# A hybrid decoder block on eight cores: elementwise work moved from VectorE to GpSimd, and the order of first-use weight pieces changed

## What was changed

- **Rope.** Before, VectorE formed `t1 = qkraw*cos`, `t2 = psum*sin` and `t1+t2`. Now GpSimd forms the first product and the sum, and VectorE only the product that reads PSUM. Temporaries alternate between `t1, t2` and `cbuf[1], cbuf[0]`.
- **Norm 1.** The four row scalings `xn1` of a chunk (128x1024 each) are done by GpSimd; `xn2` stays on VectorE.
- **Short conv.** The two small copies of carried columns (128x2) move to GpSimd.
- **`mul`.** The product of the SiLU of the gate with the value stands at the end of the step of its own `silu`, no longer at the start of the next step; the channel part has one step fewer.
- **Weight pieces.** The pieces for the third adaLN vector and `wo` are placed in chunk 0's projection and rope; those for adaLN vectors 3, 4, 5 and the first four `w_up` blocks in its attention and output projection. The `w_down` pieces come one per step among the `w_up` pieces, with two cast buffers of their own (`wd_ob`) in place of halves of `wsu`. One staging buffer fewer (`NSG` 4).
- The reloads of `wsu` for chunk 1 start in the last `val` steps of chunk 0, and the first eight reads of `wdn_bf` at its last `val` step.

```diff
-NSG = 5
+NSG = 4
...
-    yield from (("wup", j, h) for j in range(NJ) for h in range(2))
-    yield from (("wdn", j, 0) for j in range(NJ))
+    yield from (("wup", j, h) for j in range(4) for h in range(2))
+    for t in range(NJ):
+        if 0 < t < NJ - 3:
+            yield from (("wup", t + 3, h) for h in range(2))
+        yield "wdn", t, 0
...
+        if c == 0 and t >= 14:
+            yield list(pieces("ada", 2))[t - 14]
         yield None, 2.2
-    yield from staged(5, ["rope_mm", "rope_ev"], 1.8)
+    if c == 0:
+        yield "ada", 2
+        yield "gev", 0
+    k = 0
+    for st in staged(5, ["rope_mm", "rope_ev"], 1.8):
+        yield st
+        if c == 0 and st[0] is None and k < 8:
+            yield from pieces("wo", k)
+            yield from pieces("wo", k + 1)
+            k += 2
...
+    late = []
     if c == 0:
-        yield from pieces("ada", 2)
-        yield "ada", 2
-        yield "gev", 0
-    for k, st in enumerate(staged(4, ["sc", "pv", "anorm", "ayn", "atr", "aev"], 2.2)):
+        p3, p4, p5 = [list(pieces("ada", v)) for v in (3, 4, 5)]
+        w = [x for j in range(4) for x in pieces("wup", j)]
+        late = (p3 + p4[:4] + [("ada", 3)] + p4[4:] + p5[:4] + [("ada", 4), ("mod", 1)] + p5[4:] + w[:4]
+                + [("ada", 5), ("gev", 1)] + w[4:])
+    for st in staged(4, ["sc", "pv", "anorm", "ayn", "atr", "aev"], 2.2):
         yield st
-        if c == 0 and k % 4 == 3 and k < 32:
-            yield from pieces("wo", k // 4)
-    yield from staged(8, ["wo", "wo_ev"], 2.2)
+        if st[0] is None:
+            yield from late[:2]
+            late = late[2:]
+    for st in staged(8, ["wo", "wo_ev"], 2.2):
+        yield st
+        if st[0] is None:
+            yield from late[:2]
+            late = late[2:]
+    yield from late
...
-    if c == 0:
-        for i in range(4):
-            yield "tr2", i
-        for v in (3, 4):
-            yield from pieces("ada", v)
-            yield "ada", v
-        yield "mod", 1
-        for i in range(4):
-            yield "ev2", i
-        yield from pieces("ada", 5)
-        yield "ada", 5
-        yield "gev", 1
-    else:
-        yield from staged(4, ["tr2", "ev2"], 2.2)
+    yield from staged(4, ["tr2", "ev2"], 2.2)
...
-    for t in range(NJ + 3):
-        if t >= 3:
-            yield "mul", t - 3
-        if c == 0 and t + 2 < NJ:
-            yield from pieces("wup", t + 2)
+    for t in range(NJ + 2):
...
             yield "silu", t - 2
+            yield "mul", t - 2
+        if c == 0 and 0 < t < NJ - 3:
+            yield from pieces("wup", t + 3)
+        if c == 0 and t < NJ:
+            yield from pieces("wdn", t)
...
-            if c == 0 and ph == 0:
-                for jw in range(j + 4 if j else 0, min(j + 8, NJ)):
-                    yield from pieces("wdn", jw)
...
+            elif kind == "wdn" and p >= 2:
+                e.wait_ge(d_wdo[p % 2], 16 * (p // 2))
...
 # VectorE
-                    e.tensor_tensor(out=t1[:], in0=qkraw[:, i, :], in1=cosT[:], op=ALU.mult)
                     e.wait_ge(*filled(key))
-                    e.tensor_tensor(out=t2[:], in0=ps[b][:, :], in1=sinT[:], op=ALU.mult).then_inc(ps_free[b], 1)
-                    e.wait_ge(*freed(key))
-                    if i < 4:
-                        e.tensor_tensor(out=qr[:, i, :], in0=t1[:], in1=t2[:], op=ALU.add).then_inc(s_qk, 1)
...
+                    if i >= 2:
+                        e.wait_ge(s_qk, 5 * c + i - 1)
+                    e.tensor_tensor(out=(t2 if i % 2 == 0 else cbuf[0])[:], in0=ps[b][:, :], in1=sinT[:],
+                                    op=ALU.mult).then_inc(ps_free[b], 1)
...
 # GpSimd
+                elif n == "xn1":
+                    if i == 0:
+                        e.wait_ge(s_rstd[0], c + 1)
+                        if c > 0:
+                            e.wait_ge(*filled(("tr2", c - 1, 3)))
+                    e.tensor_scalar(out=xn[i], in0=xin[c % 2][:, i, :], scalar1=rs_y[:, i:i + 1],
+                                    scalar2=None, op0=ALU.mult).then_inc(s_xn[0], 1)
...
+                    e.tensor_copy(out=ub[s2][:, 0:2], in_=ucar[:, cc, :]).then_inc(s_uin, 1)
+                    e.wait_ge(*freed(("win", c, i)))
+                    e.wait_ge(s_uin, 4 * c + cc + 1)
+                    e.tensor_copy(out=ucar[:, cc, :], in_=ub[s2][:, T:T + 2]).then_inc(s_uout, 1)
+                elif n == "rope_ev":
+                    ta, tb = (t1, t2) if i % 2 == 0 else (cbuf[1], cbuf[0])
...
+                    e.tensor_tensor(out=ta[:], in0=qkraw[:, i, :], in1=cosT[:], op=ALU.mult).then_inc(s_rt, 1)
+                    e.wait_ge(s_rt, 5 * c + i + 1)
+                    e.wait_ge(*freed(("rope_mm", c, i)))
+                    if i < 4:
+                        e.tensor_tensor(out=qr[:, i, :], in0=ta[:], in1=tb[:], op=ALU.add).then_inc(s_qk, 1)
...
 # SyncE
-                    upto = min(c * NJ + i + NWU + 1, NJ * NCH) if c else 0
+                    upto = min(c * NJ + i + NWU + 1, NJ * NCH)
...
+                    if c == 0 and i == NJ - 1:
+                        for k in range(NWD):
+                            load_wd(k)
+                        issued["wd"] = NWD
```

More of the change, by code:

```diff
@@ L113, in mixer_order @@
         yield None, 1.2
-    if c == 0:
-        for i in range(4):
-            yield "tr2", i
-        for v in (3, 4):
-            yield from pieces("ada", v)
-            yield "ada", v
-        yield "mod", 1
-        for i in range(4):
-            yield "ev2", i
-        yield from pieces("ada", 5)
-        yield "ada", 5
-        yield "gev", 1
-    else:
-        yield from staged(4, ["tr2", "ev2"], 2.2)
-def ffn_order(c):
-    if c == 0:
-        yield from pieces("wup", 0)
-        yield from pieces("wup", 1)
-    for t in range(NJ + 3):
-        if t >= 3:
-            yield "mul", t - 3
-        if c == 0 and t + 2 < NJ:
-            yield from pieces("wup", t + 2)
+    yield from staged(4, ["tr2", "ev2"], 2.2)
+def ffn_order(c):
+    for t in range(NJ + 2):
         if t < NJ:
@@ L174, in schedule @@
     TF = sum(i for n, i in ffn_order(0) if n is None)
-    TM = sum(i for n, i in mixer_order(0) if n is None)
+    TM = sum(i for n, i in mixer_order(1) if n is None)
     tf = tm = 0.0
@@ L305, in build_nc @@
         stg = [sb(f"stg{i}", [128, D]) for i in range(NSG)]
+        wd_ob = [sb(f"wd_ob{i}", [128, D], BF16) for i in range(2)]
         Wo_sb = sb("Wo_sb", [128, 8, D], BF16)
@@ L383, in build_nc @@
         d_swu = [sem(f"d_wup_out{i}") for i in range(NWU)]
-        d_wdo = [sem(f"d_wdown_out{i}") for i in range(8)]
+        d_wdo = [sem(f"d_wdown_out{i}") for i in range(2)]
         d_gfin = sem("d_gfin")
@@ L405, in build_nc @@
         s_sq3 = sem("act_sq_final")
-        s_xn = sem("dve_xn")
+        s_xn = [sem("pool_xn1"), sem("dve_xn2")]
+        s_rt = sem("pool_rope")
+        s_kz0 = sem("pool_kz0")
+        s_uin = sem("pool_conv_in")
+        s_uout = sem("pool_conv_out")
         s_c0 = sem("act_conv0")
@@ L440, in build_nc @@
         unit_no = {x: u for u, x in enumerate(UNITS)}
-        def wd_half(p):
-            return wsu[(p // 2 + 2) % NWU][:, 4 * (p % 2):4 * (p % 2) + 4, :]
         def target(u):
@@ L453, in target @@
             if kind == "wdn":
-                return wd_half(p).rearrange("p k n -> p (k n)")
+                return wd_ob[p % 2][:]
             buf = wsi[p % NWI] if kind == "win" else wsu[p % NWU]
@@ L530, in _ @@
                     if i == 0:
-                        e.wait_ge(s_xn, 8 * c + (8 if n == "tr2" else 4))
+                        e.wait_ge(s_xn[n == "tr2"], 4 * (c + 1))
                     _, pb, full = start_use((n, c, i))
@@ L836, in _ @@
                         e.wait_ge(*freed(("wo", c - 1, 7)))
+                        e.wait_ge(s_qk, 5 * c)
                     e.tensor_copy(out=kf[:], in_=posi[:]).then_inc(v_seq, 1)
@@ L856, in _ @@
                                     op1=ALU.max).then_inc(s_rr, 1)
-                elif n in ("xn1", "xn2"):
-                    w = int(n == "xn2")
+                elif n == "xn2":
                     if i == 0:
[L860 to L864, removed]
+                        e.wait_ge(s_rstd[1], c + 1)
+                    e.tensor_scalar(out=xn[i], in0=xin[slot][:, i, :], scalar1=rs_y[:, 4 + i:5 + i],
+                                    scalar2=None, op0=ALU.mult).then_inc(s_xn[1], 1)
                 elif n == "win_ev" and i >= 17:
@@ L876, in _ @@
                     bc = bcol[:, i:i + 1]
-                    e.wait_ge(v_seq, nv)
-                    e.tensor_copy(out=ub[s2][:, 0:2], in_=ucar[:, cc, :])
                     e.wait_ge(*filled(key))
@@ L882, in _ @@
                         e.wait_ge(s_c0, 4 * c + cc - 1)
+                        e.wait_ge(s_uout, 4 * c + cc - 1)
+                    e.wait_ge(v_seq, nv)
                     e.scalar_tensor_tensor(out=ub[s2][:, 2:T + 2], in0=ps[b][:, :], scalar=bc, in1=xs_sb[s2][:],
```

(65 more changed lines are left out.)

## What the kernel has to compute

```python
c_act = jax.nn.silu(c)
mod = c_act @ ada_w[l] + ada_b[l]                 # six vectors: shift, scale, gate, twice
h = rms_norm(x, norm1_g[l]) * (1.0 + sc1) + sh1
proj = h @ w_in[l] + b_in[l]                      # 8 q heads, 2 kv heads, and gb, gc, xs (512 each)
q = rope(q, positions); k = rope(k, positions)
y_attn = sliding_window_attention(q, k, v, sinks) # window 128
y_conv = gc * causal_dwconv3(gb * xs, conv_w[l])
y = concat([rms_norm(y_attn, ...), rms_norm(y_conv, ...)])
x = x + g1 * (y @ w_o[l])
h = rms_norm(x, norm2_g[l]) * (1.0 + sc2) + sh2
gate, val = split(h @ w_up[l])                    # 2816 each
f = jax.nn.silu(causal_dwconv3(gate, ffn_conv_w[l], ffn_conv_b[l])) * val
x = x + g2 * (f @ w_down[l])
return rms_norm(x, final_norm_g)
```

## The kernel as it stood

| | before |
|---|---|
| time, median of 3 runs | 3614.58 us (3605.87 to 3621.99) |
| profiled execution, its own time | 3612.04 us |
| its span on the slowest core | 3610.5 us (the eight cores: 3585.5 to 3610.5) |
| TensorE (PE) busy | 2964.1 us, 82% |
| VectorE (DVE) busy | 1680.3 us, 47% |
| ScalarE (ACT) busy | 1335.6 us, 37% |
| GpSimd (POOL) busy | 423.1 us, 12% |
| mean granted TensorE clock, slowest core | 0.928 |
| bytes moved | 508.18 MB, mean 141 GB/s |
| weight stage loads | 140 pieces of 512 KB |

### One profiled run, no edit

How to read it: one execution, slowest core, us unless ns; L and a number is a source line. 1 busy time by engine, 2 the same in 40 slices (tenths; PEclk the granted TensorE clock), 3 DMA queues, 4 the chain that set the end, 5 groups by cost and what they waited for, 6 DMA issues and landing times.

```text
span 3610.5 us, 51780 instructions; the slowest of 8 cores (3585.5 to 3610.5 us)
## 1 busy us (share of the span) xinstructions
PE 2964.1 (82%) x15588; PEld 1358.6 (38%) x15588; DVE 1680.3 (47%) x2791; ACT 1335.6 (37%) x2499; POOL 423.1 (12%) x861
## 2 busy tenths in 40 slices
PE   2447468889898888989888898979888898988887
PEld 1223223434344343434434343434434343443443
DVE  1424524545354554545455454535445453545543
ACT  2213124343342534334353434434343433435331
POOL 3244111010100000000000001010010101000000
PEclk9769789999999999999999999999999999999998
DMA  7679544334242433434243443424343342434333
GB/s 225 199 235 287 199 137 149 118 131 149 94 157 92 157 116 132 143 116 142 88 161 111 138 138 122 141 77 172 105 146 124 133 147 86 167 93 155 112 123 114
DMA packets 216265, 508.18 MB, mean 141 GB/s; under 512 B 24768, under 2 KB 115392, under 8 KB 216000
## 3 DMA queue, kind: packets, MB, share of 16 engines
q1 hardware_dynamic: 199792, 445.11, 38.3%
q0 software_dynamic: 16208, 59.78, 4.4%
HBM read 449.22 MB, written 55.57 MB: 140 GB/s over the span
## 4 chain that ended last, share of the span: by engine, by line
PE 61%; DVE 12%; issue 10%; ACT 8%; DMA 6%; POOL 2%; DVEq 1%; SPq 0%; ACTq 0%; POOLq 0%
PE ps L634 25%; PE ps L649 14%; PE ps L552 11%; PE ps L618 6%; ACT sb_pT L743 2%; ACT sb_hTf L713 2%; DMA sb_stg<-ada_w 2%; DVE sb_t L912 1%; PE ps L581 1%; DVE sb_a1b L969 1%; DVE sb_fT L980 1%; DMA sb_wdn<-wdn_bf 1%; DMA sb_stg<-w_up_l 1%; PE ps L584 1%; ACT sb_cbuf L683 1%
## 5 line engine op out<-in xcount | busy, mean ns | idle before, releaser
L634 PE MATMUL ps<-sb_hTf,sb_wsu 128*128 128x512 bf16 x5632 | 1327.3, 391 | 251.8 <-ACT sb_hTf L713 138.8
L634 PEld LDWEIGHTS ps<-sb_hTf,sb_wsu 128*128 128x128 bf16 x5632 | 554.2, 100 | 962.1 <-issue 373.3
L649 PE MATMUL ps<-sb_wdn,sb_fT 128*128 128x512 bf16 x2816 | 670.1, 393 | 101.0 <-DMA sb_wdn<-wdn_bf 74.0
L969 DVE SCALAR_TENSOR_TENSOR sb_a1b<-ps,sb_fcw,sb_a1b 128x511 f32<-128x511 f32 x352 | 263.2, 748 | 560.4 <-ACT sb_gcar L771 560.1
L552 PE MATMUL ps<-sb_hTm,sb_wsi 128*128 128x512 bf16 x2176 | 498.4, 382 | 23.3 <-DMA sb_wsi<-ws_bf 12.7
L649 PEld LDWEIGHTS ps<-sb_wdn,sb_fT 128*128 128x128 bf16 x2816 | 281.4, 101 | 462.5 <-issue 166.5
L767 ACT ACTIVATE sb_a1b<-ps,sb_fcb,sb_fcw 128x512 f32<-128x512 f32 x352 | 272.5, 774 | 337.2 <-PE ps L634 323.0
L552 PEld LDWEIGHTS ps<-sb_hTm,sb_wsi 128*128 128x128 bf16 x2176 | 213.5, 98 | 286.5 <-issue 35.1
L973 DVE SCALAR_TENSOR_TENSOR sb_a1b<-ps,sb_fcw,sb_a1b 128x510 f32<-128x510 f32 x352 | 263.5, 749 | 37.9 <-DVE sb_a1b L969 1.4
L1034 POOL TENSOR_TENSOR sb_a1b<-sb_a1b,sb_gfix 128x2 f32<-128x2 f32 x330 | 79.6, 241 | 1519.8 <-DVE sb_a1b L973 1519.8
L777 ACT ACTIVATE sb_a1b<-sb_a1b 128x512 f32<-128x512 f32 x352 | 223.0, 633 | 61.1 <-POOL sb_a1b L1034 58.4
(11 more groups left out here) (116 smaller groups left out, 2320.5 us busy)
## 6 DMA issues: line engine op xcount, KB each, us to landing
sb_wsu<-ws_bf SPq DMA_DIRECT2D x330, 512.0 KB, 3.5
sb_wdn<-wdn_bf SPq DMA_DIRECT2D x704, 128.0 KB, 2.2
sb_wsi<-ws_bf SPq DMA_DIRECT2D x135, 512.0 KB, 4.4
sb_xin<-x SPq DMA_DIRECT2D x32, 1024.0 KB, 7.2
out<-sb_xin POOLq DMA_DIRECT2D x32, 1024.0 KB, 5.3
sb_stg<-ada_w SPq DMA_DIRECT2D x48, 512.0 KB, 7.3
sb_stg<-w_up_l SPq DMA_DIRECT2D x44, 512.0 KB, 11.0
ws_bf<-sb_wsu POOLq DMA_DIRECT2D x22, 512.0 KB, 9.0
```

The costliest lines, as they stand in the source:

```text
L634: ins = e.matmul(p[:, :], lhsT=wsu[k % NWU][:, kc, off:off + 128], rhs=hTf[:, kc, :], start=kc == 0, stop=kc == 7)
L649: ins = e.matmul(ps[tt][:, :], lhsT=fT[:, j, tt * 128:(tt + 1) * 128], rhs=wdn[k % NWD], start=j == 0, stop=j == NJ - 1)
L969: e.scalar_tensor_tensor(out=a1[:, 1:T], in0=ps[b][:, 0:T - 1], scalar=fcw[:, i * 3 + 1:i * 3 + 2], in1=a1[:, 1:T], op0=ALU.mult, op1=ALU. ...
```

## A guess before measuring

The weights' first passage was taken to bound the kernel until about 550 us, then TensorE in list order; gains of 40 and 55 us (about 95) first and 7 us afterwards gave 3515 us, range 3455 to 3590 us.

## On the chip

New time over old: 1.0252, so slower.

| | before | after |
|---|---|---|
| median | 3618.28 us | 3710.47 us |
| profiled execution, its own time | 3612.04 us | 3701.34 us |
| span of the profiled execution, slowest core | 3610.5 us | 3699.5 us |
| first row of the final norm, chunk 0 | 559.5 us | 546.4 us |
| last row of the final norm, chunk 15 | 3597.7 us | 3688.0 us |

The change is slower: ratio to the kernel before 1.0252, 95% interval 1.0184 to 1.032. The forecast was 3515 us. (Medians of this and of later runs can include executions with a die at a lower clock; the ratios leave these out, so the comparisons go by the ratios and by the profiled executions.)

The account below looks back on a forecast made before the run.

Parts of the forecast that it names:

- 95 us won in the first chunk's weight loading: First regime, until about 550 us: 40 us from chunk 0's attention plus 55 us at `dn`, about 95 us gained.
- 7 us in the chunks after it: Second regime, TensorE in list order with short waits: 0.5 us per chunk gained, 7 us in all.
- the price of the scaling, and its missing term: GpSimd called slower from its 128x1024 cast at 1.08 us; no term in the sum for norm 1's scalings.
- The rival that was named, rope on GpSimd: GpSimd's rope, ahead of gate conv fix-ups, delays SiLU and scores 8 us per chunk, 120 us: 3640 us; slower chance 0.07.
- 40 us from filling the idle DMA time of chunk 0's attention: Chunk 0's attention: 16.8 MB of pieces moved into idle DMA time, about 51 us of transfer, 40 us gained.
- 55 us from `dn` no longer waiting for w_down: Chunk 0's `dn`: its 74.0 us wait for w_down goes, the gate loop carries three pieces per step, 55 us gained.
- the loop's transfers: Chunk 0's gate loop: about 60 MB at 300 GB/s, 200 us, about as long as channel part plus chunk 1's mixer.
- VectorE's relief is worth little in the steady chunks: Later chunks: VectorE loses rope, norm 1 and copy operations but is half idle; 0.5 us per chunk gained.
- the wait of the gate and value matmuls on norm 2's result (`hTf`): Later chunks: TensorE's largest wait on VectorE, 101.8/12 = 8.5 us per chunk, on norm 2's chain, stays.
- Two counts: Per chunk: VectorE loses 10 operations of rope, and TensorE's waits on VectorE are 7 us.

## Looking back

### Why the prediction was wrong

The forecast was 3515 us, 95 us won in the first chunk's weight loading and 7 us in the chunks after it. Measured was 3710 us, a ratio of 1.0252 to the kernel before.

**The main cause is norm 1's row scalings on GpSimd.** A 128x1024 scaling from float32 to bf16 takes 2.84 us there and 0.75 us on VectorE. Four follow each other, 11.4 us against 3.0, and TensorE's transposes of norm 1 wait for the last. TensorE works its list in order, so with them everything behind waits, the channel part of the chunk before too. With these scalings alone put back on VectorE the changed kernel took 3573.1 us, a ratio of 0.9855 (0.9755 to 0.9956); with them alone moved to GpSimd the kernel before took 3739.5 us, 1.0321 (1.0235 to 1.0407). With two of the four on each engine the changed kernel took a ratio of 0.9957 (0.9942 to 0.9972): the loss follows the length of GpSimd's chain.

Where the time goes is seen between the first and the last final norm. The changed kernel needs 3141.6 us for this stretch, and 3029.0 with the scalings back on VectorE, 112.6 less. TensorE's waits for the scalings, then its busy time over the stretch (us, PE busy, matmuls, granted clock, DMA share, GB/s), first in the changed kernel, then with the scalings back:

```profile
PE ps L537 <- POOL sb_pT L1042: 95.5, 14, 8.5
...
546.40:3688.00 3141.60, 2723.33 (x13902) 0.93 0.38 124
```

```profile
PE ps L537 <- DVE sb_pT L865: 13.9, 9, 1.9
...
532.70:3561.70 3029.00, 2683.38 (x13902) 0.95 0.40 129
```

The waits for the scalings make 81.6 of the 112.6 us. The same 13902 matmuls are also busy 40.0 us longer, which is the clock, below; the rest of TensorE's idle time is 9 us shorter. A delay of GpSimd's other work behind the scalings does not show in it: TensorE's gate and value matmuls waited 156.0 us on VectorE's conv in the changed kernel and 152.8 us with the scalings back, and `dn` 37.8 and 38.1 us on VectorE's product.

**The step that failed first: the price of the scaling, and its missing term.** The forecast took from the trace that GpSimd casts 128x1024 in 1.08 us, called GpSimd slower, priced rope, and put no term for norm 1 into the sum. At the rate of the cast, four scalings would have been 4.3 us against 3.0, small. The cast was the wrong row to go by: with the same shape and types a `TENSOR_SCALAR` takes 2.84 us, and 2.77 us with a constant for the factor. The kernel before had no GpSimd `TENSOR_SCALAR` of that size; such a gap calls for a second price in the sum, since at 2.84 us the operation decides the sign. In the Trainium skill, GPSIMD Engine Reference, section Engine selection, GpSimd is put at about half VectorE's speed for elementwise operations with two inputs and "1-input is roughly line-rate". Rope's two-input operations agree (1.16 and 1.27 us against 0.69), and so does the cast (1.05 us for 1024 elements a row); the scaling does not, and here the measurement decides.

**Position on the path.** VectorE was 47% busy, and the forecast concluded that relieving it brings little. That half was right. The other half was not drawn: work taken from an engine that isn't the limit and given to a slower one stays on every dependence chain that it was on. The scalings stand between the norm's reciprocal root and the transposes. In the kernel before there was little slack: the transposes of both norms waited only 12.2 us on scalings in all, in seven waits, but at one boundary (1633.7 to 1638.5 us) they started 1.5 us after the last scaling ended, and at the next they already waited 0.4 us for it. VectorE's four scalings took 4.8 us there from the first start to the last end, with operations of the channel part between them, against 11.5 us on GpSimd. Moving the scalings made a chunk 8.1 us longer in the kernel before (202.5 to 210.6), and putting them back made it 7.5 us shorter in the changed kernel (209.4 to 201.9): 8.6 and 8.0 us per norm 1, as the fifteen intervals hold fourteen. This is more than the wait, which averages 6.8 us in the changed kernel (95.5 us in 14 waits); the rest lies in the clock.

**TensorE's clock carried about a third of the loss.** In windows of 5 us at one chunk boundary of the changed kernel (length, PE busy, matmuls, granted clock, DMA share, GB/s):

```profile
1650.00:1655.00 5.00, 1.20 (x6) 1.00 0.47 153
1655.00:1660.00 5.00, 4.38 (x13) 0.66 0.01 2
1660.00:1665.00 5.00, 0.92 (x5) 0.80 0.34 105
1665.00:1670.00 5.00, 2.45 (x18) 0.50 0.00 0
1670.00:1675.00 5.00, 5.00 (x22) 0.68 0.00 0
1675.00:1680.00 5.00, 4.52 (x31) 1.00 0.27 105
```

and at a boundary of the kernel with the scalings back on VectorE:

```profile
1602.00:1607.00 5.00, 4.26 (x13) 0.66 0.11 43
1607.00:1612.00 5.00, 4.58 (x35) 1.00 0.35 105
```

TensorE is busy 1.20 of 5 us at full clock up to 1655; then, through the wait for the scalings, the granted clock is 0.66, 0.80, 0.50 and 0.68, and it is back at 1.00 behind the 5 us in which TensorE was busy throughout. 0.50 is the lower level, 1.2 GHz of 2.4. As a mix of the two levels these windows hold about 14 us at the lower one (an estimate from the four figures), and the boundary with the scalings on VectorE about 3 us. From 1000 to 3400 us the transposes average 243 ns against 219, and the mean granted clock is 0.92 in the changed kernel against 0.95 both before and with the scalings back. The price is the 40.0 us of busy time above. Since the same edit takes away the waits and this busy time, it belongs to the cost of the scalings.

**The rival that was named, rope on GpSimd, is not the cause.** Rope's operations took 1.16 and 1.27 us there, close to the estimate of 1 to 1.2 us. With rope alone put back on VectorE the changed kernel took a ratio of 1.0316 (1.0173 to 1.046): none of the loss came back. Per chunk the traces have 201.9 us with rope on GpSimd and 202.9 without (scalings on VectorE in both), 209.4 and 211.7 (scalings on GpSimd in both). The rival's mechanism, a slower GpSimd holding up TensorE, was the right one with the wrong operation in it; the forecast had given any loss over 0.5% a chance of 0.07.

**The second step that failed: 95 us in the first chunk.** The forecast had counted 40 us from filling the idle DMA time of chunk 0's attention and 55 us from `dn` no longer waiting for w_down. With norm 1 and rope on VectorE, so that only the new order of the pieces and the small parts are left, the first chunk's final norm started at 529.8 us against 559.5: 30 us won. The 40 us did not appear: the gate loop started at 247.1 us against 243.8. More pieces were loaded by then, but attention now waited for them. The 74 us that `dn` had waited for w_down did go; `dn` to the final norm took 80 us instead of 138. But the gate loop with three pieces per step took 203 us instead of 178. So 58 us were won behind the loop and 25 lost in it. The forecast had put the loop's transfers at about 60 MB and 200 us, at 300 GB/s, and had them hidden under the TensorE work of chunk 0's channel part and chunk 1's mixer together. That work includes `dn`, and `dn` starts only behind the loop. The loop moved 52 MB (203 us at 257 GB/s) and took the 200 us by itself, with 80 us behind it. In it TensorE sat idle 32.5 us for reloads of w_in blocks for chunk 1, against 12.4 us before, and the same channel and projection matmuls were busy 13 us longer. These reloads take some 11 us each in a loop in which the DMA share is 0.80 on average; whether the number of their buffers, the order in which SyncE issues them, or the bandwidth in the loop's first part sets its length was not tried and stays open.

**What was right.** That VectorE's relief is worth little in the steady chunks: 0.5 us per chunk was forecast, and with the scalings on VectorE a chunk took 201.9 us against 202.5 before, with rope on VectorE as well 202.9. The executions of the kernel before differ by as much (3605.87 to 3621.99 us, 1 us per chunk), so that the effect is small is shown, and its sign is not. One reading behind this term failed: the wait of the gate and value matmuls on norm 2's result (`hTf`) was to stay. From 1000 to 3400 us these matmuls waited 180.7 us before, 101.8 of it on `hTf` and 37.9 on VectorE's conv; with the scalings back they waited 142.1 us, none of it on `hTf` and 115.6 on the conv. With the scalings alone moved in the kernel before, 115.2 us on `hTf` were still there, so this came with the new order of the steps, and the wait in large part changed its name only. Two counts were also short: rope takes 11 operations off VectorE, as the key's sum is done in two halves, and TensorE's waits on VectorE before lack the 23.3 us of `dn`, with which they are 9 us per chunk and not 7. Neither changes the sum.

### What to carry to other kernels

Moving work from a half-idle engine to an idler one pays only where the receiving engine's chain, at its own measured price per operation and not at that of a related one, fits into the slack at that place; read the slack from the time between the producer's end and the consumer's start, not from busy shares. When the trace has no row of the operation on its new engine, carry two prices through the sum, and if the sign depends on which is true, widen the range across it. If an operation is too long there, splitting it over both engines loses less: two rows on each gave a ratio of 0.9957, four on GpSimd 1.0252 and none 0.9855. And a wait of TensorE can cost more than its length: 81.6 us of waits came with 40.0 us more of busy time for the same matmuls at a lower granted clock.

### What the runs showed of the hardware

- GpSimd `TENSOR_SCALAR`, 128x1024 float32 to bf16: 2.84 us with a per-row factor, 2.77 us with a constant. GpSimd cast of the same shape and types: 1.05 us. GpSimd `TENSOR_TENSOR` 128x512: 1.16 us (bf16 and float32 to float32), 1.27 us (float32 to bf16). VectorE does the scaling in 0.75 us.
- The price of a TensorE wait includes the granted clock behind it: through the waits for four GpSimd scalings it fell to 0.50 to 0.80 in windows of 5 us, and over the fifteen chunks behind the first the same 13902 matmuls were busy 2723.3 us against 2683.4 us with the scalings on VectorE.
- VectorE's scaling is slower while GpSimd works beside it. In the kernel with two rows on each, the 66 scalings of VectorE in the window average 878 ns; if the 44 of norm 2 took the 749 ns that they took in the changed kernel, the 22 of norm 1 took 1136 ns. Among GpSimd's casts at the start of the kernel before, the same operation averaged 1118 ns. This agrees in direction with the Trainium skill, SBUF — State Buffer, section SBUF: two separate sides, where a port pair is shared by VectorE and GpSimd as a lock that one of them holds for a whole instruction.
